# Loading the first half of x through two issuing engines instead of one

### What is the reference?

```python
def rms_norm(x, g):
    y = x * lax.rsqrt(jnp.mean(x * x, axis=-1, keepdims=True) + EPS)
    return y * g

def trunk_layer(x, pe, mixer, ffn1, mix_g, merge_w, ffn2, ple):
    x = x + 0.5 * swiglu_ffn(x, *ffn1)      # D_MODEL 1024, D_FF 2816: w_in 1024x5632, w_out 2816x1024
    h = rms_norm(x, mix_g)
    o_a, o_b, state = mixer(h)              # band attention with a table of relative biases, forgetting attention
    x = x + merge_branches(h, o_a, o_b, *merge_w)
    x = x + 0.5 * swiglu_ffn(x, *ffn2)
    x = x + per_layer_embedding(x, pe, *ple)
    return x, state
```

### What does the change do?

The odd tiles of the first half of x are issued by ScalarE, ahead of its four small transfers, and the even tiles by SyncE, which comes to its weight pairs four issues sooner. Destinations, sizes and semaphores stay as they were.

```diff
+            for m in range(1, KD, 2):
+                act.dma_start(x[:, m, 0:HALF], x_t[m, :, 0:HALF]).then_inc(x_in[0][m], 16)
             act.dma_start(gain[:], gains).then_inc(gain_in, 16)
             act.dma_start(consts[:], constants).then_inc(blocks_in, 16)
             act.dma_start(onehot[:], buckets_hot).then_inc(table_in, 16)
...
-            for m in range(KD):
+            for m in range(0, KD, 2):
                 load_x(0, m)
             load_pair(0, 0)
             load_pair(1, 1)
```

### What does the profiler show before the change?

The page is one execution under the profiler, slowest core; times in us unless marked ns, Lnnn a source line. Parts: engine busy times, 40 slices in busy tenths (PEclk is TensorE's granted clock), DMA queues, the critical chain, the costliest instruction groups (busy, mean ns, idle before and its releaser), DMA issues. The chain is left out here.

```text
span 1171.4 us, 19722 instructions; the slowest of 8 cores (1141.6 to 1171.4 us)
## 1 busy us (share of the span) xinstructions
PE 1160.5 (99%) x7986; PEld 1062.8 (91%) x7986; DVE 757.2 (65%) x1167; ACT 455.8 (39%) x847; POOL 453.2 (39%) x324
## 2 busy tenths in 40 slices
PE   9999999999999999999999999999999999999998
PEld 8999999999998999999999999878877779999998
DVE  4888777777779887777777778946884543222213
ACT  5444344444444444444444445404215561100001
POOL 0166566655533366655556540403135350000000
PEclk8999999999999999999999999999999999888888
DMA  8233233323322223323222331214665636777783
GB/s 265 76 113 102 89 113 113 103 101 113 113 77 104 83 81 108 109 92 107 95 100 77 107 126 62 91 33 129 204 201 163 196 116 219 234 236 236 230 256 108
DMA packets 46450, 154.60 MB, mean 132 GB/s; under 512 B 5652, under 2 KB 8796, under 8 KB 45764
## 3 DMA queue, kind: packets, MB, share of 16 engines
q1 hardware_dynamic: 45960, 153.11, 40.4%
q10 hardware_dynamic: 400, 0.23, 0.1%
HBM read 148.08 MB, written 6.35 MB: 132 GB/s over the span
## 5 line engine op out<-in xcount | busy, mean ns | idle before, releaser
L564 PE MATMUL psum<-h_hi,other_hi 128*128 128x256 f32 x608 | 174.5, 287 | 0.0
L564 PE MATMUL psum<-h_lo,other_hi 128*128 128x256 f32 x608 | 174.1, 286 | 0.0
L564 PE MATMUL psum<-h_hi,other_lo 128*128 128x256 f32 x608 | 174.0, 286 | 0.0
L564 PE MATMUL psum<-h_hi,gate_hi 128*128 128x256 f32 x584 | 166.9, 286 | 0.8 <-DVE gate_lo L492 0.5
L564 PE MATMUL psum<-h_hi,gate_lo 128*128 128x256 f32 x584 | 165.9, 284 | 0.0
L564 PE MATMUL psum<-h_lo,gate_hi 128*128 128x256 f32 x584 | 165.9, 284 | 0.0
L1872 POOL TENSOR_TENSOR hid_lo<-prod,hid_hi 128x256 fp32r<-128x256 f32 x80 | 76.8, 994 | 168.1 <-ACT hid_hi L1082 131.2
L564 PE MATMUL psum<-hid_hi,w_lo 128*128 128x512 f32 x320 | 132.0, 412 | 0.0
L564 PE MATMUL psum<-hid_lo,w_hi 128*128 128x512 f32 x320 | 131.8, 412 | 0.0
L564 PE MATMUL psum<-hid_hi,w_hi 128*128 128x512 f32 x320 | 131.7, 412 | 0.0
L1488 DVE SCALAR_TENSOR_TENSOR x<-psum,x 128x512 f32<-128x512 f32 x176 | 117.9, 681 | 21.2 <-PE psum L564 20.9
(11 more groups left out here) (288 smaller groups left out, 2396.3 us busy)
## 6 DMA issues: line engine op xcount, KB each, us to landing
plain<-plain_units SPq DMA_DIRECT2D x69, 512.0 KB, 4.7
gate_raw<-ffn_units SPq DMA_DIRECT2D x44, 512.0 KB, 4.3
other_raw<-ffn_units SPq DMA_DIRECT2D x44, 512.0 KB, 4.6
w_raw<-ffn_units SPq DMA_DIRECT2D x44, 512.0 KB, 3.3
w_raw<-plain_units SPq DMA_DIRECT2D x31, 512.0 KB, 4.7
raw<-plain_units SPq DMA_DIRECT2D x10, 512.0 KB, 4.8
x<-x_t SPq DMA_DIRECT2D x16, 256.0 KB, 10.1
w_raw<-split_units SPq DMA_DIRECT2D x7, 512.0 KB, 3.4
```

The lines of the kernel that those rows point to most:

```text
L564: mm = pe.matmul(out, w, m, start=first and n == 0, stop=last and n == 2, skip_group_check=onto)
```

### What were the times without the change?

| | |
|---|---|
| median of 3 runs | 1168.7 us (1152.35 to 1170.74) |
| profiled execution | 1173.2 us; span of core 7, the slowest, 1171.4 us |
| spans of the cores | 1141.6 to 1171.4 us |
| mean granted TensorE clock | 0.973 on core 0, 0.933 on core 7 |
| busy share of core 7 | PE 99%, PEld 91%, DVE 65%, ACT 39%, POOL 39% |
| first feed-forward product (L638) starts | 20.50 us |
| x tiles, issue to landing (16 loads of 256 KB) | 10.1 us median |

### What did the forecast say?

The prediction took TensorE, busy 99% of the span, as the bound, and added a table landing about 4 us later: 1168.7 + 4 = about 1172 us, range 1155 to 1178, with 0.97 for within 2%.

### Faster or slower?

New time over old: 1.0145, so slower.

The kernel became slower: 1177.68 us median of 20 runs (1162.26 to 1268.84) against 1168.45 us median of 20 runs before (1150.67 to 1240.75), 9.2 us more. The ratio of the compared runs is 1.0145, with a 95% interval of 1.0103 to 1.0186. It is above the ratio of the two medians, 1177.68 / 1168.45 = 1.0079. The times before lie in two groups, four of 20 at 1150.67 to 1152.61 us and most at 1165 to 1171 us, while after the change one lies at 1162.26 us and nearly all at 1175 to 1180 us. Some executions are slower because some cores are granted a lower TensorE clock, and the ratio compares only the faster executions of each kernel, among which the group near 1151 us weighs more. Group with group, the step is 9 to 11 us.

A forecast was written before the change was run, and what follows sets the result against it.

The forecast's parts named there:

- TensorE as the bound: Whole kernel: TensorE is busy 99% of the span, so only moving the feed-forward products' start at 20.50 us matters.
- nothing given back: From the first feed-forward product on: whatever is won or lost at that start is carried to the end.
- The table as the gate: Start of the kernel: the bias table, landing at 9.86 us, sets the feed-forward start through TensorE's fixed order.
- x in the slack: Loading of x: it has about 0.7 us of slack, so x arriving at most some 1 us sooner wins nothing.
- the gain vector: ScalarE's queue: the vector that VectorE's additions wait for comes late too, but ahead of the table; no size given.
- When the table lands: ScalarE's queue: behind four tiles of x the table lands at 13 to 14.5 us, against 9.86.
- the other way that the prediction allowed for: ScalarE's queue: small transfers don't wait for tiles, x lands 1 us sooner, about 1168 us or less; no separate chance.
- Its issue: ScalarE's queue: four issues of 0.44 us move the table's issue from 2.14 to about 3.9 us.
- The sum: Whole kernel: table 3 to 4.6 us later, likeliest 4, all on TensorE's path, giving about 1172 us.

### Why was the prediction right about the path and wrong about the size?

**The main cause.** The change put four tiles of x, 1 MB, ahead of the 1 KB bias table on ScalarE's queue, and TensorE's program wants that table before it sums the squares. The table's product started at 18.0 us instead of 9.5 us on the mean of the cores, and the first feed-forward product at 30.4 us instead of 20.5 us. The kernel before, with nothing but the one-hot positions and the table issued at about 10 us instead of 2, took 1134.6 to 1135.4 us, the changed kernel 1135.1 to 1136.4 us, and the kernel before 1124.4 to 1126.9 us, all on one chip and with a mean granted clock of at least 0.988 on every core. So a late table alone costs about 9.7 us, of the 10.3 us lost there.

**TensorE as the bound, and nothing given back.** The prediction said that TensorE's 99% of busy time makes every us at the start a us at the end. Right: the start moved by 9.8 us on the mean of the cores, and the times by 9 to 11 us.

**The table as the gate, x in the slack.** Right in kind. It said that the table, and not the last tile of x, sets the start, with 0.7 us of slack for x. It read this from core 7; before the change three of the eight cores stood 0.73 to 1.36 us in the middle of the sums for the squares, so x had no slack there. After the change no core did: the squares are done 0.9 us sooner, at 13.16 us on the slowest core, while TensorE stands idle for 10.40 us until the table lands. With the table's product moved behind the sums, the first feed-forward product started at 25.5 us, 4.8 us sooner. But the prediction passed over the gain vector in half a sentence: in that run VectorE waited for it until 14.22 us on the slowest core, and the first feed-forward product was still 5.0 us later than before the change. Two small transfers were late, and either would have slowed the kernel.

**When the table lands: the step that failed.** The prediction took the table's landing to be 13 to 14.5 us, from the 10.1 us that a tile of x needed plus its later issue. That is 3 to 4.6 us late, where the table's product was 8.5 us later on the mean. The 10.1 us of a tile stood for the whole way of the table, but between the tiles and the table lie three other small transfers. ScalarE's queue had 960 packets to move, 576 of them for the tiles and 384 for the small transfers. It had moved 593 by 12 us, shortly before the landing that was forecast, and the last 367 took until 18.7 us on the slowest core. SyncE's queue was full of weights and x beside them, and the two queues advanced by nearly equal numbers of packets, 322 beside 325 between 10 and 15 us, while ScalarE's moved 0.27 MB and SyncE's 1.12 MB. The table took 13.5 us from issue to landing, against 7.7 before; the other way that the prediction allowed for, small transfers that don't wait for the tiles ahead of them, did not come about. Its issue was late too, at 5.1 us on the mean where 3.9 us were forecast, but the queue was still full long after that, so it wasn't the issue that held the table. When SyncE was made to hold its weights back until the table was there, the table's product started at 11.4 to 13.3 us, and the one run took 1171.2 us against 1170.2 us before. So with the same tiles ahead of it the table is only 2.7 us late on the mean; the other 6 us come from SyncE's traffic. That run removed both the turns and the load on the DMA engines, so that it is the turns is argued from the packet counts and not shown apart. When the small transfers were put first instead, the table was early, but the last odd tile then released its square only at 19.7 us on the slowest core, the first feed-forward product started at 27.1 us, and the kernel was still 0.6% slower than before.

The Trainium skill, "DMA: Bandwidth & Descriptors", section "Issuing engines are not separate DMA queues", says that transfers of all engines run on the same 16 DMA engines and interleave, and that a second issuing engine saves only time of issue. The trace agrees: the eight issues of SyncE took 5.27 us before, the two times four took 1.8 us side by side, and x was squared only 0.9 us sooner.

**The clock behind the wait: a term that the sum did not have.** The prediction moved the stretch from the table to the first feed-forward product as a block of 10.64 us. It took 12.36 us, since TensorE, after standing still for 10 us, was granted 0.50 throughout it, the 1.2 GHz level: the 32 sums took 6.99 instead of 6.12 us and the table's product 1.87 instead of 1.02 us. Before the change the level fell only near 12 us, in the middle of the sums. On the mean the stretch grew from 11.05 to 12.36 us, 1.3 us of the 9.8; the 11.05 us include 0.4 us of waiting for squares. With a warm-up of 56 instead of 24 products, the core that waited only 0.47 us needed 4.55 us for the sums and 9.07 us for the stretch; cores that waited 1.8 to 2.3 us needed 11.05 to 11.50 us, and cores that waited 3 to 5 us gained nothing. The Trainium skill, "TensorE: Matmul & The Clock Gate", section "Part 1: The HAM clock gate", says that the throttled state is the default and that activity releases it. The trace agrees in part: the level fell in the wait and rose during the feed-forward products. But from 18 to 31 us TensorE was busy for 12.27 of 13.00 us and stayed at 0.50, and before the change it was busy for all of 10 to 14 us while the level fell. Being busy did not hold or bring back the higher level in these two stretches.

**The sum.** Forecast: 4 us, all from the landing. Measured: about 8.5 us from the late table and 1.3 us from the longer stretch behind it, together 9.8 us at the first feed-forward product. The path and the direction were right; the forecast size was less than half of the measured one.

**What stays open.** Before the change four of 20 runs lay near 1151 us, after it one of 20 near 1162 us; this makes the ratio of 1.0145 larger than the 0.9% measured on another chip at a clock of 0.988 or more, and no run here says whether the change has a part in it. Nor was the late gain vector tried with an early table, so what it costs alone is known only from the run with the table's product moved away.

### What carries over to other kernels?

Spreading a load over two issuing engines divides the issues, not the bandwidth. Before putting bulk ahead of anything on a queue, look for the smallest transfer behind it and ask who stands first in program order behind that: here 1 KB held the busiest engine for 10 us. And here a queue of small packets beside one of large packets advanced by packets and not by bytes, so its delay is better estimated in packets of both queues than in the bytes ahead of it: the 384 packets of 0.21 MB needed about 7 us.

### What did the runs show of the hardware?

- Two queues with work moved nearly equal packet counts in each 5 us between 5 and 15 us (327 and 335, then 322 and 325), at 0.60 and 0.62 MB in one stretch and at 0.27 and 1.12 MB in the other. Before 5 us the counts were 151 and 199.
- An issue on ScalarE took 0.41 to 0.45 us for the first four of the kernel before, and 0.74 to 0.83 us for the four behind the tiles on the slowest core after the change. With the order turned round, the four tiles issued behind the small transfers took 0.72 us each, so slower issues were also seen without tiles ahead of them.
- A transfer of 16 KB took 3.4 us to land as the first of ScalarE's queue, and 13.0 us behind 1 MB of tiles with SyncE's weights beside it.
- After a wait of 0.47 us TensorE did the table's product at its higher level, 1.02 us, and fell to the lower one in the middle of the sums (a granted clock of 0.97 from 20 to 21 us, 0.50 from 21 to 22 us). After a wait of 10 us it was at the lower level for the whole 12.4 us ahead of the feed-forward products.
- TensorE's clock fell from 0.95 (10 to 12 us) to 0.50 (12 to 14 us) while the engine was busy for all of both stretches.
